# Weight stream of a two-layer encoder on 8 cores: every other pair of chunks issued by GpSimd in two stretches

### What does this kernel compute?

```python
def reference(x, ...):          # x (1, 512, 1024), DEPTH = 2, D_FF = 2816
    for l in range(DEPTH):
        h = rmsnorm(x, norm_mix[l])
        proj = h @ w_in[l]                      # u 512, q 512, k 128, v 128
        a = multiscale_pool(u, pool_w[l], pool_scale[l]) @ w_branch_pool[l]
        q, k = rope(q, pos), rope(k, pos)
        b = swa_sink_attention(q, k, v, sinks[l]) @ w_branch_attn[l]
        gates = jax.nn.sigmoid(h @ w_gate[l] + b_gate[l])
        g_a, g_b = gates[..., :D_MODEL], gates[..., D_MODEL:]
        x = x + (g_a * a + g_b * b) @ w_out[l]
        h2 = rmsnorm(x, norm_ffn[l])
        x = x + (jax.nn.silu(h2 @ w_ffn_gate[l]) * (h2 @ w_ffn_up[l])) @ w_ffn_down[l]
    return rmsnorm(x, norm_final)
```

### Which lines change?

15 of the 50 pairs, those that begin with chunk 26, 30, ... 54 and with chunk 78, 82, ... 102, are issued by GpSimd on its own queue, after its work of layer 0 and of layer 1. The pairs between them and all others stay with SyncE. Both engines keep the two waits before each issue. A pair of GpSimd's counts its landing in a semaphore of its own, one for each slot that it uses.

```diff
+OF_POOL = [load for load in LOADS if len(load) == 2 and load[0] // 2 % 2 and load[0] in (*range(26, 58), *range(78, 106))]
+
+def counted_at(load):
+
+    return load[0] % SLOTS + (SLOTS if load in OF_POOL else 0)
+
 def arrived(n):
 
     i = LOAD_OF[n]
-    at = LOADS[i][0] % SLOTS
-    return at, 16 * sum(load[0] % SLOTS == at for load in LOADS[:i + 1])
+    at = counted_at(LOADS[i])
+    return at, 16 * sum(counted_at(load) == at for load in LOADS[:i + 1])
...
-        landed = [sem(f"landed{i}") for i in range(SLOTS)]
+        numbers = sorted({counted_at(load) for load in LOADS})
+        landed = {i: sem(f"landed{i}") for i in numbers}
...
+        def ends(load):
+
+            n, w = load[0], sum(WIDTHS[m] for m in load)
+            at = n % 2 * SLOT
+            src = stream[OFFSETS[n]:OFFSETS[load[-1] + 1]].rearrange("(p w) -> p w", w=w)
+            return ring[n % SLOTS // 2][:, at:at + w], src
...
             for load in LOADS:
                 n, last = load[0], load[-1]
+                if load in OF_POOL:
+                    continue
...
-                w = sum(WIDTHS[m] for m in load)
-                at = n % 2 * SLOT
-                sp.dma_start(ring[n % SLOTS // 2][:, at:at + w], stream[OFFSETS[n]:OFFSETS[last + 1]].rearrange("(p w) -> p w", w=w)
-                             ).then_inc(landed[n % SLOTS], 16)
+                dst, src = ends(load)
+                sp.dma_start(dst, src).then_inc(landed[counted_at(load)], 16)
...
+            def load_pairs(chunks):
+
+                for load in OF_POOL:
+                    if load[0] in chunks:
+                        n, last = load
+
+                        pool.wait_ge(products, LOADS[LOAD_OF[last - SLOTS]][-1] + 1)
+                        at, count = arrived(last - FLIGHT)
+                        pool.wait_ge(landed[at], count)
+                        dst, src = ends(load)
+                        nc.gpsimd.dma_start(dst, src).then_inc(landed[counted_at(load)], 16)
...
+                load_pairs(range(26, 58) if l == 0 else range(78, 106))
```

### Where does the old version spend its time?

The page is one execution under the profiler, slowest core; times in us unless marked ns, Lnnn a source line. Parts: engine busy times, 40 slices in busy tenths (PEclk is TensorE's granted clock), DMA queues, the critical chain, the costliest instruction groups (busy, mean ns, idle before and its releaser), DMA issues.

```text
span 351.0 us, 3814 instructions; the slowest of 8 cores (348.0 to 351.0 us)
## 1 busy us (share of the span) xinstructions
PE 333.9 (95%) x1535; PEld 208.7 (59%) x1535; DVE 159.4 (45%) x182; ACT 146.0 (42%) x168; POOL 26.7 (8%) x61
## 2 busy tenths in 40 slices
PE   7699999999999999999999999999989999999775
PEld 6263378777675888888988886534323333345443
DVE  3322836969968778868877764003020200000001
ACT  3314467766683866766766634114110220111001
POOL 1683020300000000000000000400000000000000
PEclk9898899999888888888888889889987988889999
DMA  7999999999999999999999999999999999999992
GB/s 188 314 350 331 347 343 331 329 345 342 334 336 351 336 340 340 329 355 334 338 340 347 334 339 323 356 351 332 347 340 335 353 338 329 324 318 345 340 340 93
DMA packets 9646, 115.27 MB, mean 328 GB/s; under 512 B 1094, under 2 KB 1350, under 8 KB 2076
## 3 DMA queue, kind: packets, MB, share of 16 engines
q1 hardware_dynamic: 9452, 114.90, 96.7%
q10 hardware_dynamic: 176, 0.13, 0.1%
HBM read 114.76 MB, written 0.26 MB: 328 GB/s over the span
## 4 chain that ended last, share of the span: by engine, by line
PE 81%; DMA 13%; DVE 3%; ACT 2%; issue 1%; SPq 0%; DVEq 0%; ACTq 0%
PE psum L680 20%; PE psum L646 13%; DMA ring<-stream 13%; PE psum L647 12%; PE psum L648 12%; PE psum L669 8%; PE psum L637 3%; PE psum L627 3%; PE psum L738 1%; PE psum L741 1%; DVE ring_lo L1227 1%; ACT w_hi L384 1%; PE psum L1036 1%; PE psum L814 1%; PE psum L872 1%
## 5 line engine op out<-in xcount | busy, mean ns | idle before, releaser
L1227 DVE TENSOR_TENSOR ring_lo<-ring,w_hi 128x2048 fp32r<-128x2048 f32 x47 | 107.6, 2289 | 41.1 <-ACT w_hi L384 40.9
L384 ACT ACTIVATE w_hi<-ring 128x2048 fp32r<-128x2048 f32 x47 | 89.6, 1914 | 43.0 <-PE psum L648 36.5
L680 PE MATMUL psum<-ring,nT 128*64 128x512 f32 (+2 forms) x288 | 64.5, 601 | 0.2 <-DVE nT L1492 0.2
L646 PE MATMUL psum<-w_hi,n_lo 128*128 128x512 f32 (+1 forms) x120 | 50.2, 419 | 0.0
L648 PE MATMUL psum<-w_hi,n_hi 128*128 128x512 f32 (+1 forms) x120 | 48.6, 405 | 0.0
L647 PE MATMUL psum<-ring_lo,n_hi 128*128 128x512 f32 (+1 forms) x120 | 48.6, 405 | 0.0
L680 PEld LDWEIGHTS psum<-ring,nT 128*64 128x64 f32 x288 | 21.3, 148 | 36.5 <-issue 34.7
L669 PE MATMUL psum<-ring,nT 128*128 128x512 f32 (+1 forms) x64 | 29.0, 611 | 3.5 <-DMA ring<-stream 3.5
L646 PEld LDWEIGHTS psum<-w_hi,n_lo 128*128 128x128 f32 x120 | 25.3, 211 | 5.8 <-issue 1.7
L648 PEld LDWEIGHTS psum<-w_hi,n_hi 128*128 128x128 f32 x120 | 25.3, 211 | 4.6
L647 PEld LDWEIGHTS psum<-ring_lo,n_hi 128*128 128x128 f32 x120 | 25.3, 211 | 4.4 <-issue 0.3
(11 more groups left out here) (211 smaller groups left out, 336.8 us busy)
## 6 DMA issues: line engine op xcount, KB each, us to landing
ring<-stream SPq DMA_DIRECT2D x45, 2048.0 KB, 12.4
ring<-stream SPq DMA_DIRECT2D x9, 1024.0 KB, 12.6
ring<-stream SPq DMA_DIRECT2D x3, 1536.0 KB, 9.4
ring<-stream SPq DMA_DIRECT2D x2, 1792.0 KB, 10.7
x<-x_main SPq DMA_DIRECT2D x1, 668.0 KB, 6.0
poolw<-pool_w SPq DMA_DIRECT2D x1, 512.0 KB, 14.1
ring<-stream SPq DMA_DIRECT2D x1, 512.0 KB, 10.8
ring<-stream SPq DMA_DIRECT2D x2, 256.0 KB, 6.5
```

The lines of the kernel that those rows point to most:

```text
L384: return nc.scalar.activation(dst, src, ACT.Copy, scale=scale)
L646: nc.tensor.matmul(out, lhs_lo[:, k, :], hi, start=start, stop=False)
L680: mm = nc.tensor.matmul(psum[h * HALF:(h + 1) * HALF, bank, 0:width], lhs(k), w[:, 2 * i + h, :], start=k == k_first, stop=k == k_last)
L1227: nc.vector.tensor_tensor(ring_lo[n % SLOTS][:, 0:WIDTHS[n]], place(n), w_hi[:, j % HI_SLOTS, 0:WIDTHS[n]].bitcast(F32), ALU.subtract).the ...
```

### How fast was the old version?

| | |
|---|---|
| time, median of 3 runs | 353.87 us (353.64 to 354.49) |
| time of the profiled execution | 352.75 us |
| its span, slowest core (all cores) | 351.0 us (348.0 to 351.0) |
| PE busy | 333.9 us, 95% |
| VectorE, ScalarE busy | 159.4 us and 146.0 us |
| GpSimd busy | 26.7 us, 8% |
| DMA | 115.27 MB, mean 328 GB/s over the span |
| share of 16 DMA engines taken by SyncE's queue (q1) | 96.7% |
| load of a pair (2048 KB), issue to landing | 12.4 us median of 45 |
| store of 160 KB at the end, issue to landing | 1.8 us |

### What happened to the run time?

Slower: a run takes 2.7% more time than it did.

The changed kernel takes 363.43 us (362.26 to 366.22, 6 runs) against 354.18 us of the kernel before beside it: ratio 1.0274, 95% interval 1.025 to 1.0298. It is slower by 9.3 us.

What follows compares the result with a forecast made beforehand. The prediction took the weight stream to bound the kernel and added about 1.3 us for some 15 restarts at 1:1: 353.9 + 1.3 = 355.2 us. It predicted 355.0 us, range 351.8 to 361.5 us.

Steps and rivals of the forecast that it cites:

- What bounds the kernel: Weight stream, 75 to 180 and 240 to 325 us: DMA engines busy 1.00 and 0.99; standing time there comes back in full.
- The mechanism: Each queue holds one pair and is empty between landing and restart; 0.1 us lost at some 15 restarts, about 1.3 us.
- The price of a restart: At a queue's restart after a landing: estimated 1 to 2 us, perhaps more on GpSimd, from a 160 KB store taking 1.8 us.
- the case that nothing covers it: No restart covered by the other queue's rest: 15 times 0.5 us would give 361 us.
- How much the other queue covers: At a restart, the other queue's rest of several us covers it, leaving 0.1 us lost for each.
- the case of two queues that finish close together: Where the two queues finish close together, the other queue's rest doesn't cover a restart; no size given.
- The other side: Two active queues overlap transfer ends and starts: 2% over 340 GB/s for 190 us saves 3.7 us, 350.2 us; faster 0.22.

### Why was the prediction wrong?

The change gave 15 of the 50 pairs of weight chunks (2 MB, one transfer each) to GpSimd's queue and kept the rule of two pairs under way. I forecast 355.0 us with a range up to 361.5 us; it took 363.4 us against 354.2 us.

**Main cause.** With one pair in each queue, a queue runs dry at every landing, and the DMA engines stand still for what the other queue doesn't cover. On the slowest core of the profiled execution they stood still for 10.9 us of the 200 us in which both engines issue (shares of 0.92 over 115 us and 0.98 over 85 us), where the kernel before had shares of 1.00 and 0.99. The time that the queues of the weights took hardly changed, 340.8 us against 339.4 us. With the 15 pairs left to GpSimd, but three pairs under way from there to the end, the shares were 1.00 and the kernel was level with the one before (ratio 0.9983, 0.996 to 1.0007). The third pair alone isn't what did it: with SyncE issuing everything it gave only 0.5% (ratio 0.9953), where the split kernel went from 1.0274 to 0.9983. That settles that queues that run dry are the cause.

**What bounds the kernel: right.** I said that the weight stream does, and that standing time comes back in full. With SyncE alone and one pair under way for 8 pairs, the engines of the slowest core stood still for about 23 us, and the kernel took 20.8 us longer, nearly all of it, though TensorE was busy for 105 of the 115 us in which this happened.

**The mechanism: right, and counted too low.** The failed step is the sum: "0.1 us lost for each of some 15 restarts, about 1.3 us". Measured were 10.9 us over 30 restarts on the slowest core. The 0.1 us came from no row, and 15 times 0.1 us is 1.5 us, not 1.3; this slip is small beside what was off in its terms:

- The number. Not only GpSimd's 15 pairs restart a queue: SyncE's 15 between them do so too, as its queue also holds one pair only. There are 30: 16 in the first stretch and 14 in the second.
- The price of a restart. I took 1 to 2 us from a store of 160 KB that lands in 1.8 us, and for the case that nothing covers it 0.5 us, below my own estimate. In the run with one pair under way a restart cost 2.6 us (a single run, 20.8 us for 8). A load of 2 MB has a part that a small store doesn't show: the 16 DMA engines end it unevenly, over about 2 us, and only the last one releases the next issue. The first packet comes 0.9 to 2.4 us after the issue. Uncovered, 30 restarts would be 78 us by this price, so my upper bound of 361 us for that case couldn't hold.
- How much the other queue covers. I named the case of two queues that finish close together, and gave it no price. Nothing in the rule holds them apart. They started the first stretch 5.4 to 7.1 us apart on every core and closed up: on the slowest core to some 2.3 us, and about 9 us were lost there; on another the gap stayed near 5.6 us, and 1.2 us were lost. Over the eight cores a smaller gap by and large went with a larger loss. On the slowest core the loss came to 10.9 / 30 = 0.36 us a restart, nearly all of it in the first stretch.

**What I left out: the worst of eight cores.** How far the two queues close up differs between the cores, and the slowest core differs from run to run (core 0 had 362.6 us in one and 350.8 us in another). The metric takes the worst of eight. The mean span of the cores rose by 6.6 us in the profiled execution, the slowest one by 11.6 us. An average loss for each pair, as I counted it, isn't what the slowest core pays.

**The other side: didn't happen.** I gave a chance of 0.22 to a faster kernel, by two queues moving more at once; at its price of 350.2 us it lay outside my own range, which began at 351.8 us. With two queues kept full (three pairs under way) the engines moved 340 GB/s, as with one. The Trainium skill, "DMA: Bandwidth & Descriptors", section "Issuing engines are not separate DMA queues", says that transfers started by the sync, scalar or GpSimd engine run on the same 16 DMA engines and interleave, so that issuing from several saves only the time of issuing. The trace agrees: SyncE's issue takes 0.33 us of the some 6.2 us that a pair takes at 340 GB/s, so there was little to save, and beside a pair under way it holds nothing up.

**GpSimd's queue itself: a small part.** With all 30 pairs of the two stretches in its queue, two under way, the engines stood still for 1% at most, yet the kernel was slower by 0.7% (2.5 us), and the engines moved 331 to 338 GB/s between 85 and 200 us in place of 339 to 343. For 15 pairs with three under way the second queue cost 0.9 us beside SyncE alone with the same depth, hardly clear of the noise. So of the 9.3 us about 1 us is put down to the queue as such, an estimate from differences of medians, and the rest to standing engines.

**Still open:** what makes the two queues close up. It can be GpSimd's later restart (it issued about 0.5 us later after a landing than SyncE): both runs above kept its queue from running dry, so they don't say how much of the standing time is due to the engine that was chosen. A split over SyncE and ScalarE, whose queues the profile both calls hardware_dynamic (GpSimd's software_dynamic), would help to tell; it wasn't run. With three pairs under way each issue also waits for a landing in the other queue, which ties the two together; how much of the gain is this, and how much the second pair in the queue, wasn't taken apart.

### What carries over to other kernels?

A limit on transfers under way is a limit for each queue once they are split: count how many each queue holds, and give it a second one before its first lands, or leave them in one queue. Where loads are the bound and a next load waits for a landing, price an uncovered restart from a load of the same size (here 2.6 us for 2 MB), and count it on every queue that the split touches, not on the new one alone. On several cores ask for the worst core, not for the mean.

### What did the runs show of the hardware?

- A load of 2 MB with no other beside it took 7.9 to 9.6 us from issue to landing. The first packet came 0.9 to 2.4 us after the issue. In the one shown, the engines moved up to 426 GB/s over 2 us, and the last 2 us ran at a share of 0.19.
- GpSimd's queue restarts later than SyncE's. After a landing GpSimd mostly issued 0.55 us later (at most 0.9), with 0.53 us of its own time for each issue, and SyncE 0.06 us later. In the packet records of the split kernel (cores 0 and 3) its landings came 0.8 to 1.3 us after the last data packet; SyncE's came after 0.3 to 0.45 us where its load was alone, and in the split kernel after 0.3 to 1.8 us.
- Two queues that each hold one load and each wait for their own landing closed up, from 5.4 to 7.1 us between the issues to a median of 2.3 to 5.6 us, further on some cores than on others.
- Three pairs under way by SyncE alone gained 0.45% over two (ratios 0.9955 and, on another chip and with three to the end, 0.9953), though the engines had hardly any standing time to lose (shares of 1.00 and 0.99); no run here says why.
